# Causal mask as a matmul, the second trunk one head ahead, scores ahead of query chunks

## The chip, the core and the metric

The kernel runs on one core of a Trainium2 chip. Five engines work side by side from their own instruction queues and meet at semaphores: TensorE (PE, with its weight loads PEld), VectorE (DVE), ScalarE (ACT), GpSimd (POOL) and SyncE (SP). Transfers run on DMA engines; SyncE and GpSimd issue them. The metric is device time in microseconds (us). Before the change it is 1874.5 us, the median of three runs (1873.56 to 1874.55).

## What is computed

A decoder block on 512 tokens of width 1024, all in float32. First a trunk: a norm, a mixer of latent attention (8 heads, causal over blocks of 128) beside chunkwise retention (4 heads), then cross-attention to 256 memory tokens (4 heads). Then an expert layer, which is where most of the bytes are:

```python
q = (t @ w_pq).reshape(T, PEER_HEADS, 2, PEER_DKEY // 2)          # 8 heads
s = jnp.einsum('thpd,pkd->thpk', q, sub_keys)                     # 2 x 128 keys
top_s, top_i = lax.top_k(s, PEER_TOPK)                            # 16 of each half
best_s, best_c = lax.top_k(all 256 sums of pairs, PEER_TOPK)
expert = i1 * PEER_KEYS + i2
gate = jax.nn.softmax(best_s, axis=-1)
act = gelu(einsum('thkd,td->thk', u_experts[expert], t))
out = einsum('thk,thkd->td', gate * act, v_experts[expert])
```

Each token picks 16 experts for each of 8 heads, and for each of them one row of `u_experts` and one of `v_experts` (1024 floats each) are gathered.

## The kernel before

The tokens are four blocks of 128 (one token per partition). Two groups of two blocks, (0, 1) and (2, 3), go through the trunk one after the other. A "head" of the expert layer is one head of one block, so there are 32 heads, 8 per block; head 16 is the first of the second group. Each head has 33 steps (`HEAD_STEPS`): 16 dot products of a `u` row with the tokens on VectorE, one step in which ScalarE takes the gelu of the dots and VectorE forms `pick_w = acts * gate_scale * gate` (L1267), and 16 steps that add a weighted `v` row. The `v` steps are divided: `PE_SHARE` of them (8 or 11) go to TensorE as a product with a diagonal matrix that ScalarE builds from `pick_w` (L946, L529), the others to VectorE (L1275).

GpSimd gathers the rows one at a time and in order, 32 per head, 1024 in all (L1593). A row is 128 x 1024 floats. Before it issues one it waits for the head's expert numbers (`expert_ready`, written by VectorE at L1365) and until its buffer is free (`slot_free`). The buffers are a ring: 17 rows of their own; two of the residual stream, which may be used for gathers below row `X_UNTIL` = 300; six that hold the keys and values of the latent attention and join from row `KV_FROM` = 296, after the last attention; four that hold those of the cross-attention and join from `XKV_FROM` = 500.

The order of work is fixed when the program is built. Every engine's program goes through the same list of places (`places_of`), and `step_plan` spreads the expert steps over these places in proportion to shares (`SHARES`): the 16 heads of the first group over its own choose places, from the fourth on, and over the whole second trunk up to the third choose place of the second group; then `EARLY` = 8 heads over the second group's choose and late places; the last 8 heads run in a plain loop. At each `hook(g)` an engine executes its part of the place's steps. TensorE holds back the last `PE_LAG` = 5 steps.

In the choose phase (`"choose"`, four places per head) TensorE makes the queries of a head from a weight chunk (`columns_product`, two halves of 128 columns, L607), ScalarE empties them into SBUF (L899), TensorE makes the scores of the two blocks (L828), and VectorE picks the 16 best keys (`choose_keys`, L1327 to L1335) and the best pairs (`choose_pairs`, L1340 to L1365). ScalarE forms the gates from the best pairs (`gates`, L965 and L966). Pairs of a group's second block come later, at "late" places. On TensorE the order is: product of head h, then the scores of head h - 1 for both blocks, with three hooks after the first and one after the second. `choose_pairs` waits for the gates of its own head, inverts their sum (L1363), and then writes the expert numbers. SyncE loads the weight chunks into a ring of three (`w_ring`), each when the product three chunks before is done.

In the latent attention, TensorE makes a head's scores (L699), VectorE adds the causal mask to the last 128 columns in PSUM (L1405) and takes the maximum (L1408), ScalarE takes the exponential (L1061). In the first trunk's second block each head is followed by a product for the cross-attention's keys or values (L623, L632).

Of the kernel before, what the change touches and what calls it, by code (L numbers as in the profile page):

```python
# [45 lines left out]
X_UNTIL = 300  # L46
KV_FROM = 296
XKV_FROM = 500
# [10 lines left out]
FINAL_FROM = NBLK * PH - 2  # L59
LAG = 2  # L60
# [192 lines left out]
def step_plan():  # L253
# [11 lines left out]
    for g, blocks in enumerate(GROUPS):  # L265
# [6 lines left out]
        total = heads * HEAD_STEPS  # L272
        first = blocks[0] * PH * HEAD_STEPS
# [40 lines left out]
def build_trunk(nc, t, out, consts):  # L314
# [9 lines left out]
    with ExitStack() as ctx:  # L324
# [176 lines left out]
        def _(pe):  # L501
# [96 lines left out]
            def columns_product(g, kind, n, blocks, tag, src):  # L598
# [5 lines left out]
                for i in range(2):  # L604
# [4 lines left out]
                    ins.then_inc(tl.full[0], 1)  # L609
                release(g, kind, n, tl)  # L610
# [27 lines left out]
            for g, blocks in enumerate(GROUPS):  # L638
# [17 lines left out]
                for j, b in enumerate(blocks):  # L656
# [36 lines left out]
                    for h in range(H + LAG + 1):  # L693
                        if h < H:
                            if h % 4 == 0:
# [4 lines left out]
                                      start=True, stop=True).then_inc(tl.full[0], 1)  # L700
# [116 lines left out]
                for h in range(PH + 1):  # L817
                    if h < PH:
                        columns_product(g, "pq", h, blocks, ("pq", g), "f_t")
                        if h == 0:  # L820
                            hook(g)
                    if h >= 1:
                        for i in range(2):
                            pe.wait_ge(*tile(("pq", g), h - 1, i).free)
                        for j, b in enumerate(blocks):
                            tl = open_tile(("ps", h - 1, b))
                            for i in range(2):
                                ins = pe.matmul(tl.ap[:, i * KEYS:(i + 1) * KEYS],  # L828
                                                xq_t[:, (h - 1) % 2, i, j * P:(j + 1) * P], sk[:, i, :],
                                                start=True, stop=True)  # L830
                            ins.then_inc(tl.full[0], 1)
                            for _ in range(1 if j else 3):
                                hook(g)
# [56 lines left out]
        def _(act):  # L890
# [93 lines left out]
            for g, blocks in enumerate(GROUPS):  # L984
# [169 lines left out]
                for h in range(PH + 1):  # L1154
                    if h < PH:
                        for i in range(2):
                            tl = tile(("pq", g), h, i)
                            act.wait_ge(*tl.full)
                            empty(tl, xq_t[:, h % 2, i, 0:nb * P], tl.ap[:, 0:nb * P])
                        if h == 0:  # L1160
                            hook(g)
                    if h >= 1:
                        hook(g)
                        gates(h - 1, blocks[0])
                        for _ in range(nb + 1):
                            hook(g)
# [471 lines left out]
```

## Time and profile before

| | us |
|---|---|
| median of 3 runs | 1874.5 |
| profiled execution | 1873.32 |
| its span | 1870.2 |
| TensorE busy | 1299.2 |
| VectorE busy | 1306.0 |
| ScalarE busy | 400.4 |
| GpSimd busy | 1005.8 |

The span is the time from the first to the last instruction. 623 MB are moved in it, 538 of them by the gathers. The page of the profile gives each engine's busy time, 40 slices of the span, and groups of instructions with the idle time ahead of them and what ended it ("<-"). The trace behind it answers closer questions: busy times and DMA rate by stage, waits of one engine, single instructions in order of time.

### The profile page before, as it was taken

Reading aid. Unit: us, or ns where it says so; the run is one execution under the profiler, and the core shown is the slowest. Engines: PE = TensorE matmul, PEld = TensorE weight load, DVE = VectorE, ACT = ScalarE, POOL = GpSimd, SP = SyncE. Lnnn points to the kernel's source line nnn. Section 1 sums busy time; section 2 is a strip of 40 time slices with the busy share of each in tenths; the row PEclk is TensorE's granted clock in tenths of the full one; section 3 lists DMA queues with packets and bytes.
Section 4 is the critical chain, followed back from the end, with each engine's and each line's share of the span. In section 5 each row is a group of like instructions: output and inputs, shape, how many; then the busy total and the mean of one; then the engine's idle time right before and its main releaser. Section 6 shows DMA issues by size and latency. Waiting matters only on the chain.

```text
span 1870.2 us, 16659 instructions
## 1 busy us (share of the span) xinstructions
PE 1299.2 (69%) x4534; PEld 837.4 (45%) x4534; DVE 1306.0 (70%) x2774; ACT 400.4 (21%) x1029; POOL 1005.8 (54%) x1030
## 2 busy tenths in 40 slices
PE   7799899946667768798688897477565554454433
PEld 6588677824335334466455565243332222121111
DVE  1112312388888887777777777789779998977776
ACT  4422212211112423322213212112111121010201
POOL 0000000077654656766666774667767777777774
PEclk9799899978878878899899998797787777777777
DMA  6142332399987989999999999899989999999997
GB/s 210 51 145 104 119 113 70 134 376 420 384 290 264 347 339 362 419 389 413 420 421 420 420 420 404 334 378 419 419 339 380 403 404 401 410 420 420 420 420 305
DMA packets 166284, 623.10 MB, mean 333 GB/s; under 512 B 23216, under 2 KB 23472, under 8 KB 157232
## 3 DMA queue, kind: packets, MB, share of 16 engines
q0 software_dynamic: 147744, 537.99, 72.4%
q1 hardware_dynamic: 18448, 84.06, 11.9%
q8 instruction: 37, 0.61, 0.1%
q14 instruction: 55, 0.45, 0.1%
HBM read 619.88 MB, written 2.10 MB: 333 GB/s over the span
## 4 chain that ended last, share of the span: by engine, by line
PE 40%; DVE 40%; DMA 6%; issue 6%; POOL 4%; ACT 4%; POOLq 0%; DVEq 0%; ACTq 0%
DVE rows L1260 15%; PE psum L529 13%; PE psum L593 7%; PE psum L607 6%; PE psum L730 5%; DVE kv_space L1260 4%; DVE h_sb L1275 4%; DMA rows<-in_u_experts,expert 3%; POOL rows L1593 3%; PE psum L558 2%; PE psum L623 2%; DVE xkv_space L1260 2%; PE psum L632 1%; DVE psum L1275 1%; DMA kv_space<-in_v_experts,expert 1%
## 5 line engine op out<-in xcount | busy, mean ns | idle before, releaser
L1593 POOL DMA_INDIRECT rows<-in_u_experts,expert x371 | 374.8, 1010 | 568.9 <-DVE expert L1365 383.1
L529 PE MATMUL psum<-rows,diag 128*128 128x512 f32 x876 | 436.2, 648 | 243.1 <-ACT diag L946 191.9
L1260 DVE CUSTOM_DVE_ANT_0 rows<-rows,psum 128x1024 f32<-128x1024 f32 x371 | 434.1, 1218 | 12.9 <-DMA rows<-in_u_experts,expert 9.0
L1593 POOL DMA_INDIRECT rows<-in_v_experts,expert x371 | 352.0, 949 | 148.6 <-issue 85.7
L529 PEld LDWEIGHTS psum<-rows,diag 128*128 128x128 f32 x876 | 177.2, 209 | 474.8 <-issue 237.7
L607 PE MATMUL psum<-a_t,w_ring 128*128 128x256 f32 x768 | 175.5, 389 | 4.5 <-DVE a_t L1223 4.5
L607 PEld LDWEIGHTS psum<-a_t,w_ring 128*128 128x128 f32 x768 | 149.9, 196 | 29.9 <-issue 9.6
L529 PE MATMUL psum<-kv_space,diag 128*128 128x512 f32 x196 | 99.5, 655 | 75.5 <-ACT diag L946 51.9
L593 PE MATMUL psum<-w_ring,a_t 128*128 128x256 f32 (+1 forms) x704 | 150.5, 375 | 0.9 <-DVE a_t L1223 0.6
L1275 DVE SCALAR_TENSOR_TENSOR h_sb<-rows,pick_w,h_sb 128x1024 f32<-128x1024 f32 x110 | 141.3, 1285 | 4.7 <-DMA rows<-in_v_experts,expert 0.3
L593 PEld LDWEIGHTS psum<-w_ring,a_t 128*128 128x128 f32 x704 | 131.5, 192 | 21.3 <-issue 5.1
L1593 POOL DMA_INDIRECT kv_space<-in_u_experts,expert x89 | 91.2, 1024 | 56.0 <-DVE expert L1365 25.3
L730 PE MATMUL psum<-w_ring,a_t 128*128 128x256 f32 x512 | 115.2, 384 | 5.1 <-DMA w_ring<-in_w 5.1
L899 ACT ACTIVATE scratch<-psum 128x256 f32<-128x256 f32 (+3 forms) x80 | 36.5, 457 | 328.6 <-PE psum L607 200.3
L730 PEld LDWEIGHTS psum<-w_ring,a_t 128*128 128x128 f32 x512 | 97.6, 193 | 20.7 <-DMA w_ring<-in_w 6.1
L939 ACT ACTIVATE acts<-dots 128x16 f32<-128x16 f32 x32 | 6.9, 216 | 462.2 <-DVE dots L1260 462.0
L1260 DVE CUSTOM_DVE_ANT_0 kv_space<-kv_space,psum 128x1024 f32<-128x1024 f32 x89 | 104.7, 1218 | 1.6 <-DMA kv_space<-in_u_experts,expert 0.5
L946 ACT ACTIVATE diag<-cst,pick_w 128x128 f32<-128x128 f32 x304 | 96.7, 390 | 24.2 <-DVE pick_w L1267 19.7
L529 PE MATMUL psum<-xkv_space,diag 128*128 128x512 f32 x100 | 53.2, 675 | 66.5 <-ACT diag L946 44.1
L529 PEld LDWEIGHTS psum<-kv_space,diag 128*128 128x128 f32 x196 | 40.0, 211 | 129.0 <-ACT diag L946 76.5
L1593 POOL DMA_INDIRECT kv_space<-in_v_experts,expert x83 | 78.3, 944 | 25.3 <-issue 17.7
L1275 DVE SCALAR_TENSOR_TENSOR psum<-rows,pick_w,psum 128x1024 f32<-128x1024 f32 x42 | 54.2, 1290 | 29.0 <-DMA rows<-in_v_experts,expert 28.4
(166 smaller groups left out, 1594.0 us busy)
## 6 DMA issues: line engine op xcount, KB each, us to landing
w_ring<-in_w SPq DMA_DIRECT2D x70, 1024.0 KB, 7.6
rows<-in_u_experts,expert POOLq DMA_INDIRECT x371, 7.1
rows<-in_v_experts,expert POOLq DMA_INDIRECT x371, 8.2
w_ring<-in_w SPq DMA_DIRECT2D x4, 576.0 KB, 3.6
h_sb<-in_x SPq DMA_DIRECT2D x4, 512.0 KB, 5.9
out<-h_sb SPq DMA_DIRECT2D x4, 512.0 KB, 6.8
kv_space<-in_u_experts,expert POOLq DMA_INDIRECT x89, 9.8
kv_space<-in_v_experts,expert POOLq DMA_INDIRECT x83, 7.6
```

The lines of the kernel that those rows point to most:

```text
L529: ins = pe.matmul(banks[SUM_BANK + i][:, :], diag[:, (turn_no - 1) % DIAGS, :], ring[s][:, i * 512:(i + 1) * 512], start=start, stop=stop)
L558: ins = pe.transpose(tl.ap[0:rows_out, i * P:(i + 1) * P], src(i), ident)
L593: ins = pe.matmul(tl.ap[:, 0:width], a_t[:, c, j * P:(j + 1) * P], w[:, c, 0:width], start=c == 0, stop=c == DC - 1)
L607: ins = pe.matmul(tl.ap[:, 0:len(blocks) * P], w[:, c, i * P:(i + 1) * P], a_t[:, c, 0:len(blocks) * P], start=c == 0, stop=c == DC - 1)
L623: ins = pe.matmul(tl.ap[:, 0:MEM], w[:, c, i * P:(i + 1) * P], mem_t[:, c, :], start=c == 0, stop=c == DC - 1)
L632: ins = pe.matmul(tl.ap[:, 0:CW], mem_t[:, c, m * P:(m + 1) * P], w[:, c, :], start=c == 0, stop=c == DC - 1)
L730: ins = pe.matmul(tl.ap[:, half * CW:(half + 1) * CW], a_t[:, c, j * P:(j + 1) * P], w[:, c, :], start=c == 0, stop=c == DC - 1)
L899: nc.scalar.activation(dst, src, ACT.Copy, scale=scale).then_inc(tl.free[0], 1)
L946: nc.scalar.activation(diag[:, (turn_no - 1) % DIAGS, :], ident, ACT.Copy, scale=pick_w[:, k:k + 1]).then_inc(diag_ready, 1)
L1260: nc.vector.tensor_tensor_reduce(out=ring[s], in0=ring[s], in1=t_psum, scale=1.0, scalar=0.0, op0=ALU.mult, op1=ALU.add, accum_out=dots[:, ...
L1275: nc.vector.scalar_tensor_tensor(sums, ring[s], pick_w[:, k:k + 1], sums, ALU.mult, ALU.add).then_inc(dve_used, 1)
L1593: nc.gpsimd.indirect_dma_start(ring[s], None, table[0], bass.IndirectOffsetOnAxis(ap=expert[:, head, k:k + 1], axis=0)).then_inc(row_in[s] ...
```

## The change

- The causal mask becomes a second matmul into the same scores: identity times the mask, accumulated in PSUM. The addition on VectorE goes.
- `step_plan` moves `CARRY` = 33 steps, one head, from the first group's span to the second group's choose and late places; the three row numbers at which buffers leave and join the ring become smaller by 15 to 28.
- In the choose phase TensorE makes the scores of the first block, then the next head's queries with a hook between their halves and after them, then the scores of the second block. ScalarE empties one half ahead of the gates and the other after the next hook.
- The inversion of the gate sum moves from `choose_pairs` to the gelu step, with the wait for the gates; `choose_pairs` waits instead for the gates of the head before it, ahead of overwriting `best`.

```diff
-X_UNTIL = 300
-KV_FROM = 296
-XKV_FROM = 500
+X_UNTIL = 280
+KV_FROM = 281
+XKV_FROM = 472
+CARRY = 33
...
-        total = heads * HEAD_STEPS
-        first = blocks[0] * PH * HEAD_STEPS
+        total = heads * HEAD_STEPS + (CARRY if g + 1 == len(GROUPS) else 0) - (CARRY if g + 2 == len(GROUPS) else 0)
+        first = blocks[0] * PH * HEAD_STEPS - (CARRY if g + 1 == len(GROUPS) else 0)
...
                             pe.matmul(tl.ap[:, 0:(b + 1) * P], q_t[0:QK, h, :], k_mla[:, h, 0:(b + 1) * P],
-                                      start=True, stop=True).then_inc(tl.full[0], 1)
+                                      start=True, stop=False)
+                            pe.matmul(tl.ap[:, b * P:(b + 1) * P], ident, const("causal"),
+                                      start=False, stop=True).then_inc(tl.full[0], 1)
...
+                    if h == 0:
+                        columns_product(g, "pq", 0, blocks, ("pq", g), "f_t")
+                        hook(g)
+                        continue
+                    for i in range(2):
+                        pe.wait_ge(*tile(("pq", g), h - 1, i).free)
+                    for j, b in enumerate(blocks):
+                        tl = open_tile(("ps", h - 1, b))
+                        for i in range(2):
+                            ins = pe.matmul(tl.ap[:, i * KEYS:(i + 1) * KEYS],
+                                            xq_t[:, (h - 1) % 2, i, j * P:(j + 1) * P], sk[:, i, :],
+                                            start=True, stop=True)
+                        ins.then_inc(tl.full[0], 1)
+                        hook(g)
+                        if j == 0:
+                            if h < PH:
+                                columns_product(g, "pq", h, blocks, ("pq", g), "f_t", lambda: hook(g))
+                            else:
+                                hook(g)
                             hook(g)
...
+                for i in range(2):
+                    empty_queries(0, i)
+                hook(g)
+                for h in range(1, PH + 1):
+                    hook(g)
                     if h < PH:
+                        empty_queries(h, 0)
+                    gates(h - 1, blocks[0])
+                    hook(g)
+                    if h < PH:
+                        empty_queries(h, 1)
+                    for _ in range(nb):
                         hook(g)
...
                 elif step == TOPK:
+                    dve.wait_ge(soft_ready.sem, head + 1)
+                    link(nc.vector.reciprocal(gate_scale[:, head:head + 1], gate_sum[:, head:head + 1]))
                     dve.wait_ge(gelu_ready, head + 1)
...
+                if b * PH + h:
+                    dve.wait_ge(soft_ready.sem, b * PH + h)
                 link(nc.vector.max(best[:, 0:8], pairs))
...
-                dve.wait_ge(soft_ready.sem, b * PH + h + 1)
-                link(nc.vector.reciprocal(gate_scale[:, b * PH + h:b * PH + h + 1],
-                                          gate_sum[:, b * PH + h:b * PH + h + 1]))
...
-                        own = tl.ap[:, b * P:(b + 1) * P]
-                        link(nc.vector.tensor_tensor(own, own, const("causal"), ALU.add))
```

## Rows read from the trace of the kernel before

**Rows 1.** The page's 40 slices of the span (46.8 us each), rate of the transfers.

```profile
GB/s 210 51 145 104 119 113 70 134 376 420 384 290 264 347 339 362 419 389 413 420 421 420 420 420 404 334 378 419 419 339 380 403 404 401 410 420 420 420 420 305
```

**Rows 2.** Stages: length; busy us (instructions) of PE, PEld, DVE, ACT, POOL; clock; DMA share; GB/s.

```profile
376.87:577.00 200.13, 113.28 (x350) 68.01 (x351) 176.33 (x497) 30.67 (x84) 134.60 (x133) 0.77 0.96 373
577.00:725.00 148.00, 114.55 (x378) 67.04 (x377) 123.95 (x272) 49.80 (x134) 82.35 (x86) 0.85 0.84 307
...
800.00:900.00 100.00, 89.70 (x393) 68.40 (x392) 77.64 (x142) 26.54 (x57) 60.94 (x64) 0.98 1.00 403
900.00:1152.00 252.00, 207.54 (x749) 141.28 (x748) 198.10 (x339) 52.75 (x129) 179.33 (x180) 0.91 1.02 420
1152.00:1250.00 98.00, 70.57 (x236) 44.00 (x235) 71.28 (x185) 18.91 (x48) 53.18 (x55) 0.86 0.89 351
...
1350.00:1425.00 75.00, 45.24 (x120) 23.71 (x121) 64.27 (x162) 15.73 (x40) 48.50 (x50) 0.78 0.92 350
1425.00:1557.00 132.00, 69.46 (x149) 29.82 (x147) 121.43 (x259) 24.08 (x69) 101.16 (x102) 0.77 1.01 400
```

**Rows 3.** Timeline up to the first gather: start us, us, engine, line, operation [idle <-releaser].

```profile
352.62 14.05 PE L607 MATMUL psum<-a_t,w_ring 128*128 128x256 f32 x64 [1.49 <-DVE a_t L1223]
...
359.86 0.38 ACT L899 ACTIVATE scratch<-psum 128x256 f32<-128x256 f32 x1 [3.07 <-PE psum L607]
...
366.51 1.05 PE L828 MATMUL psum<-sk,scratch 128*128 128x128 f32 x8
...
367.22 0.50 DVE L1327 MAX8 key_s<-psum 128x8 f32<-128x128 f32 x2 [11.22 <-PE psum L828]
...
375.55 0.16 DVE L1363 RECIPROCAL gate_scale<-gate_sum 128x1 f32<-128x1 f32 x1
...
376.87 1.07 POOL L1593 DMA_INDIRECT rows<-in_u_experts,expert  x1 [376.42 <-DVE expert L1365]
```

**Rows 4.** VectorE's groups by line and shape: busy us, mean ns | idle before.

```profile
L1260 DVE CUSTOM_DVE_ANT_0 rows<-rows,psum 128x1024 f32<-128x1024 f32 x371 | 434.1, 1218 | 12.9 <-DMA rows<-in_u_experts,expert 9.0 <-DVE mix L1506 0.4 <-DVE h_sb L1249 0.4
L1275 DVE SCALAR_TENSOR_TENSOR h_sb<-rows,pick_w,h_sb 128x1024 f32<-128x1024 f32 x110 | 141.3, 1285 | 4.7 <-DMA rows<-in_v_experts,expert 0.3
...
L1405 DVE TENSOR_TENSOR psum<-psum,cst 128x128 f32<-128x128 f32 x32 | 9.6, 299 | 68.6 <-PE psum L699 68.3
```

**Rows 5.** Timeline, first trunk's second block, one head of the latent attention.

```profile
114.83 0.60 PE L699 MATMUL psum<-kv_space,scratch 96*128 96x256 f32 x2
...
115.53 0.30 DVE L1405 TENSOR_TENSOR psum<-psum,cst 128x128 f32<-128x128 f32 x1 [6.58 <-PE psum L699]
...
115.62 7.14 PE L623 MATMUL psum<-rows,w_ring 128*128 128x256 f32 x32
```

**Rows 6.** The query products' line: duration ns min/median/max.

```profile
L607 PE MATMUL psum<-a_t,w_ring x768: 378/380/766, 267.1 to 1374.9; 128*128 128x256 f32 x192
```

**Rows 7.** Waits of GpSimd, 1100 to 1250: us in total, times, longest.

```profile
POOL kv_space L1593 <- DVE expert L1365: 25.3, 1, 25.3
...
POOL rows L1593 <- DVE expert L1365: 6.7, 1, 6.7
```

**Rows 8.** Timeline, VectorE: second choose phase begins; tokens of the last block.

```profile
1160.46 0.50 DVE L1327 MAX8 key_s<-psum 128x8 f32<-128x128 f32 x2 [3.62 <-PE psum L828]
...
1557.67 1.29 DVE L1312 SCALAR_TENSOR_TENSOR psum<-h_sb,rstd,g_rows 128x1024 f32<-128x1024 f32 x1
```

**Rows 9.** Waits of VectorE for scores, 376.87 to 577, then 1152 to 1557.

```profile
DVE key_s L1327 <- PE psum L828: 13.3, 3, 5.6
...
DVE key_s L1327 <- PE psum L828: 43.0, 7, 10.9
```

**Rows 10.** Timeline, VectorE starts on two blocks' scores of one head.

```profile
470.82 0.50 DVE L1327 MAX8 key_s<-psum 128x8 f32<-128x128 f32 x2
...
485.81 0.49 DVE L1327 MAX8 key_s<-psum 128x8 f32<-128x128 f32 x2
```

**Rows 11.** Waits of the whole span, GpSimd for TensorE's sums.

```profile
POOL rows L1593 <- PE psum L529: 86.6, 68, 9.0
```

More of the change, by code:

```diff
@@ L596, in rows_product, with columns_product @@
                 release(g, kind, n, tl)
-            def columns_product(g, kind, n, blocks, tag, src):
+            def columns_product(g, kind, n, blocks, tag, src, between=None):
                 w = weights(g, kind, n)
@@ L609, in columns_product @@
                     ins.then_inc(tl.full[0], 1)
+                    if between and i == 0:
+                        between()
                 release(g, kind, n, tl)
@@ L817, in _ @@
                 for h in range(PH + 1):
-                    if h < PH:
-                        columns_product(g, "pq", h, blocks, ("pq", g), "f_t")
-                        if h == 0:
-                            hook(g)
[L822 to L833, printed above, removed]
+                    if h == 0:
[17 more added lines that the diff above has]
+                                hook(g)
+                            hook(g)
             for _ in range(PH * (len(GROUPS[-1]) - 1)):
@@ L1153, in _, with empty_queries @@
                 hook(g)
-                for h in range(PH + 1):
-                    if h < PH:
[L1156 to L1162, printed above, removed]
+                def empty_queries(h, i):
+                    tl = tile(("pq", g), h, i)
+                    act.wait_ge(*tl.full)
+                    empty(tl, xq_t[:, h % 2, i, 0:nb * P], tl.ap[:, 0:nb * P])
+                for i in range(2):
[3 more added lines that the diff above has]
+                    hook(g)
+                    if h < PH:
+                        empty_queries(h, 0)
[4 more added lines that the diff above has]
+                    for _ in range(nb):
                         hook(g)
-                        gates(h - 1, blocks[0])
-                        for _ in range(nb + 1):
-                            hook(g)
             for _ in range(PH * (len(GROUPS[-1]) - 1)):
```

## The prediction

> **What bounds the kernel now.** I read the slices of the page first, then a table by stage, then the waits of the engines in the stages that the table singles out. The slices [rows 1] show three regimes: some 120 GB/s until slice 8, then a dip to 264 to 390, then long runs at 420. No stage passes 421, so I take 420 GB/s as the rate of a kernel that is limited by its gathers. One gathered row is 128 x 1024 floats, 0.524 MB, thus 1.25 us at that rate; 1024 of them must be moved. After the first gather the time is therefore made of bytes at 420, which this change leaves alone, and of time lost below 420. The loss of a stage is its length times (1 - GB/s / 420) [rows 2]:
>
> - choose phase of the first group, 377 to 577: 200.1 x 47/420 = 22.4 us
> - start of the second trunk, 577 to 725: 148 x 113/420 = 39.8 us
> - 800 to 900: 4.0 us; 900 to 1152: nothing, the transfers are the bound
> - 1152 to 1250: 98 x 69/420 = 16.1 us
> - 1350 to 1425: 12.5 us; 1425 to 1557: 6.3 us
>
> That is 101 us. The change can win in two ways: an earlier first gather (nothing is gathered before 376.9) and less loss. A VectorE or TensorE microsecond saved between 900 and 1152 buys nothing.
>
> **Part 1, the first gather.** Before it, the scores of the first head stand on TensorE behind the 7 us product of the second. The timeline [rows 3] shows it: two products run from 352.62 for 14.05 us, the scores start at 366.51 behind them, VectorE has waited 11.2 us, and 9.65 us after VectorE starts (367.22) POOL issues the first gather. With the scores ahead of the product, they can go as soon as ScalarE has emptied the first head's second query half: 359.86 + 0.38 = 360.2. VectorE then starts at about 360.9: 6.3 us earlier. The reciprocal ahead of the expert numbers (0.16 us at 375.55, some 0.2 with its hand-over) leaves this chain too. Gain 6.5 us.
>
> **Part 2, the mask.** On VectorE 32 additions of 299 ns go [rows 4]. In their place TensorE gets 32 products of 128 x 128 floats. Their nearest row is the scores' own: eight instructions, four products, take 1.05 us, 0.26 us each [rows 3]. In the first trunk's second block TensorE never rests: each head's score (114.83) is followed by a 7.1 us memory product (115.62), and VectorE's addition and maximum lie beside it [rows 5]. There eight masks cost 8 x 0.26 = 2.1 us. In the first block 0.33 us of VectorE and 0.26 us of TensorE are exchanged in one chain; I take zero. The bounds for the 16 masks of the first trunk are 16 x (0.26 - 0.33) = -1 and 16 x 0.38 = +6 us (0.378 us is the shortest single matmul that the product's row has [rows 6]). I take +2. In the second trunk TensorE has spare time between 577 and 725 (114.6 of 148 busy), VectorE less (124); 8 x 0.33 = 2.6 us of VectorE go there. The first gather thus comes 6.5 - 2 = 4.5 us earlier.
>
> **Part 3, one head carried.** The steps of the first group are spread by shares: 31.9 on its own choose places, 104.1 on the second trunk, 136.0 in all. 528 steps become 495. The choose places keep 124 - 8 = 116 steps and the stage from 577 to 725 loses about 5 of 80. The second group's choose and late places hold 297 steps instead of 264.
>
> What this removes is plain in POOL's waits [rows 7]: it stood 25.3 us, and 6.7 us for the next head, because all 512 rows of the first group had been issued before the first expert numbers of the second were written. With one head left over there are 32 rows x 1.25 = 40 us to gather while those numbers are made; 40 is more than 25.3 + 6.7. The 16.1 us of that stage fall to about 2: gain 14.
>
> What it costs: the stretch from 1160.46 to 1557.67, 397 us by the two rows [rows 8], must hold one more head on VectorE: 16 x 1.22 + 5 x 1.29 = 26 us [rows 4]. Before, it used 256 rows x 1.25 + 8 weight chunks x 2.5 = 340 us of transfer (a chunk is 128 x 2048 floats), 57 us less than its length; the three losses there sum to 35, so the run-ahead of the buffers covered about 22. After, transfers want 288 x 1.25 + 20 = 380. VectorE's length is 397 + 26 minus the waits that part 4 takes. Of 43.0 us of waiting for scores [rows 9] I take 20 as gone: 403. That leaves 23 us, which the same 22 us of run-ahead cover. So the 12.5 + 6.3 us of the later stages fall to about 3, gain 16. Together the two are 30 us, of which I book 29. The new buffer limits (280, 281, 472) are moved by 15 to 28 rows, about what the carried steps shift; I book zero, and if a buffer came free too late POOL would show a wait on it.
>
> **Part 4, the order in the choose phase.** VectorE waited 13.3 us for scores in the first choose phase and 43.0 us in the second [rows 9]. Moving the 7 us product behind the first block's scores takes it from a stretch where VectorE has only one place (some 5 us of steps) to one where it has three places and the pairs: 15 us from 470.82 to 485.81 [rows 10], which is one of the short ones. But the second block's scores now stand behind the product, so part of the waiting moves there. Bounds: all 13.3 gone, or 8 waits of 7 us, 56, come instead. I take 8 us gained in the first phase. With 8 steps fewer (6.6 us) it shortens by 15 us, while its gathers need 8 x 1.25 = 10 us less: loss down by 5. For 577 to 725 I take 1.
>
> The other pieces: a reciprocal of 0.16 us per head moves to the gelu product and costs the same there; ScalarE's gate sum is a head old by then. The new wait ahead of the pair maxima asks for the preceding head's gates; behind it stand that head's pairs and all later VectorE steps, and after them POOL, but it asks for something a whole head old: zero. ScalarE now waits for a query half between the stretches of its gelu and diagonal work, so up to 3.5 us of TensorE stand ahead of diagonals, and expert sums come later. That matters: POOL waited 86.6 us in the run for buffers that these sums hold [rows 11]. Bounds: zero, where the half is done before ScalarE comes to it, and 8 x 3.5 = 28 us in the first phase; ScalarE stood waiting far more than it worked (30.7 of 200 us busy [rows 2]), so I take 2. POOL and SyncE issue the same DMAs. For 800 to 1152 I add 2 us of loss, because the second trunk's work now meets 6% fewer gathers there and TensorE was 89.7 of 100 us busy.
>
> **Sum.** -4.5 (first gather) - 5 - 1 (first choose phase, second trunk's start) + 2 (diagonals) - 29 (second choose phase) + 2 (800 to 1152) = -35.5 us. The profiled execution took 1873.3 us (span 1870.2), so 1837.8; the median of the runs is 1.2 above that: 1839.
>
> **Rivals.**
>
> 1. *Slower: the second block's scores behind the product.* If VectorE arrives at them early, it waits at each. Price, with w us of such waiting per head: 8w in the first phase and 8w in the second, whose run-ahead is already spent in part 3. The gain of 35.5 is used up at 16w = 35.5, w = 2.2 us beyond the share that I already left in; at w = 3 the kernel is at 1839 + 48 = 1887, at w = 5 at 1919. For it: the burst of expert sums (11 of 17 steps on TensorE) can fall between the two scores, as in the 10.9 us wait. Against: TensorE is busy in only 113 of 200 us there, and the products were already in that queue.
> A mechanism that would raise w: a product's single matmul took 380 ns in the median and up to 766 [rows 6], which fits the granted clock of 0.77 in this stage [rows 2], a mix of 1.2 and 2.4 GHz. A half issued after an idle stretch could then take 7 instead of 3.5 us.
> The Trainium skill (TensorE: Matmul & The Clock Gate, section "HAM oscillation — how this bites in real kernels") says that short bursts of matmuls broken by waits fall back to half clock each time. By that rule the split into halves is a cost: w = 3.5, an estimate of 1895 us. The trace agrees that both levels occur; the median shows that most of the unsplit product ran at the upper one.
> 2. *The carried head does not fit.* All 43 us of waiting remain; the last stretch needs 423 us against 380, 22 covered, 21 lost instead of 35. Then part 3 brings 14, not 29, and the sum is -20.5: 1854. For it: VectorE is busy 121 of 132 us from 1425 on [rows 2]. Against: seven waits of up to 10.9 us have the moved product behind at least four of them.
> 3. *The second trunk cannot run ahead.* TensorE is at 90% from 800 to 900 [rows 2]; if it is the bound there, the 16 rows that this stretch no longer carries save nothing: 16 x 1.25 = 20 us less gain, 1859. Against: 207.5 of 252 after 900.
> 4. *More is won.* The loss of the first two stages, 62 us, falls by a further 20: 1819. Against: carrying a head takes rows from exactly there.
> 5. *The change doesn't do what it says:* the 25.3 us wait stays because trunk and experts shift together. Without the 16.1 - 2 us of that stage it gives 1853, and 1860 if the later stages gain only half.
>
> **How the numbers follow.** Forecast (1822 to 1850) 0.58; rival 1 0.08; rivals 2 and 3 0.18 together; rival 4 0.08; rival 5 0.08. For 8 in 10 the range goes from 1816 to 1864: it leaves out rival 1, the far end of 4 and a little of 3 and 5. A measurement of this kernel tells 0.2%, 3.7 us. Slower is rival 1, 0.08. Within: 0.03, where rivals 3 and 5 meet a w of some 1 us. Faster by more than that: the rest, 0.89.
>
> **What would show it.** The first gather at 372, not 377. POOL without the 25.3 us wait, and GB/s near 420 from 800 on. VectorE's waits for scores at first blocks gone, those at second blocks no longer than before. The loss of 577 to 725 about as large as now. Wrong would be: the second choose phase longer than 1.25 us per row allows, with long waits at second blocks, or a new POOL wait on kv_space or xkv_space.

## The result, and the profile after

The changed kernel takes 1896.9 us (median of 4 runs, 1896.17 to 1897.35), the one before 1874.0 beside it. The ratio is 1.0123, 95% interval 1.0106 to 1.0141: 22.9 us slower, where 35.5 us less were forecast. The profiled span is 1895.5 us (before 1870.2).

The slices of the page, rate of the transfers, 47.4 us each [rows 1]:

```profile
GB/s 207 67 142 108 97 111 89 155 416 381 381 350 190 391 277 360 347 385 406 351 421 419 415 402 419 406 338 400 398 332 391 398 393 407 420 419 420 420 419 302
```

Slices 13 to 20 (190, 391, 277, 360, 347, 385, 406, 351) are the first two thirds of the second trunk. Before, they held 264, 347, 339, 362 and then 389 to 420; now the rate drops to 190 and 277 and is still at 351 in slice 20. The slices behind look much as they did.

The same by stage, columns as in [rows 2] (PE, PEld, DVE, ACT, POOL, clock, DMA share, GB/s). The borders are the changed kernel's own: last scores of the first group, the ends of the two blocks' latent attention, the last retention, the cross-attention's end, the first and last scores of the second group, the last block's tokens:

```profile
557.00:694.00 137.00, 99.98 (x341) 61.84 (x341) 113.64 (x255) 47.41 (x128) 72.94 (x74) 0.82 0.82 311
694.00:790.00 96.00, 75.59 (x252) 43.65 (x252) 60.35 (x102) 30.14 (x68) 57.77 (x60) 0.82 0.89 342
790.00:912.00 122.00, 100.57 (x396) 72.94 (x394) 82.65 (x154) 26.72 (x59) 71.27 (x72) 0.91 0.94 373
912.00:1060.00 148.00, 124.79 (x451) 86.06 (x450) 105.99 (x182) 33.68 (x82) 94.41 (x97) 0.92 0.99 398
1060.00:1155.00 95.00, 73.86 (x279) 51.15 (x278) 67.60 (x120) 18.53 (x46) 64.53 (x65) 0.93 1.01 409
1155.00:1440.00 285.00, 180.42 (x542) 103.57 (x541) 242.38 (x603) 50.33 (x131) 196.91 (x197) 0.81 0.98 382
1440.00:1575.00 135.00, 78.87 (x167) 33.41 (x166) 124.77 (x257) 27.36 (x73) 103.80 (x103) 0.80 1.01 391
```

Length times (1 - GB/s / 420) is the loss of a stage, as in the prediction. I worked it out for every kernel between the same events of its own profiled execution, from the first scores on: C is the first choose phase, T the second trunk, R all that follows. (e11's profiled execution was 6.7 us below its median, so its row does not add up to the median.)

| kernel | median us | ratio to before | C | T | R | span less C, T, R |
|---|---|---|---|---|---|---|
| before | 1874.0 | 1 | 28 | 45 | 50 | 1748 |
| changed | 1896.9 | 1.0123 | 24 | 77 | 49 | 1745 |
| e1: carry alone | 1907.7 | 1.0185 | 29 | 78 | 48 | 1751 |
| e2: all but the carry | 1852.6 | 0.9897 | 26 | 42 | 36 | 1745 |
| e3: scores' order alone | 1858.4 | 0.9921 | 27 | 45 | 38 | 1746 |
| e4: mask alone | 1874.5 | 1.0006 | 29 | 45 | 50 | 1748 |
| e5: old row numbers | 1896.5 | 1.0121 | 25 | 77 | 48 | 1745 |
| e6: 17 steps, spread | 1891.2 | 1.0095 | 27 | 70 | 48 | 1743 |
| e7: 33 from choose places | 1864.4 | 0.9957 | 29 | 50 | 41 | 1746 |
| e8: 33 from behind the attention | 1882.4 | 1.0047 | 26 | 67 | 45 | 1745 |
| e9: 17 from choose places | 1903.5 | 1.0148 | 22 | 88 | 44 | 1748 |
| e10: e7, one head into the loop | 1863.3 | 0.9938 | 29 | 49 | 38 | 1746 |
| e11: e8, fewer sums on TensorE | 1869.4 | 0.9963 | 26 | 49 | 42 | 1744 |
| e12: reciprocal alone | 1870.9 | 0.9979 | 29 | 41 | 49 | 1750 |
| e13: changed, fewer sums | 1884.0 | 1.0055 | 27 | 66 | 45 | 1746 |
| e14: e2, fewer sums late | 1849.1 | 0.9872 | 25 | 41 | 37 | 1743 |
| e15: e2, fewer sums early | 1847.3 | 0.9871 | 24 | 38 | 37 | 1746 |

The last column is nearly one number, 1743 to 1751. That follows from the way it is made: all these kernels gather the same rows, so it holds the time before the first scores (360 to 369 us) and the same bytes at 420 GB/s. The table explains nothing by itself; it says in which stage the transfers fell below 420. The changed kernel won 3 us in C, next to nothing in R, and lost 33 us in T (44.7 to 77.3). That its first scores come 6.3 us sooner is in the last column.

Where the 33 us are: the second trunk's first block lost 35.6 us in its attention (before 39.5), the second block 17.8 (1.5), the retention 13.7 (4.2), and what follows 10.3 (0). GpSimd's waits in the second trunk, 557 to 1155 of the changed kernel (us in total, times, longest):

```profile
POOL rows L1607 <- PE psum L530: 56.7, 26, 22.9
POOL rows L1607 <- DVE h_sb L1292: 32.8, 7, 7.2
POOL rows L1607 <- DVE dots L1275: 19.9, 40, 5.9
POOL h_sb L1607 <- PE psum L530: 14.9, 2, 14.6
POOL kv_space L1607 <- DVE dots L1275: 9.9, 9, 5.1
```

Together 134 us. In the kernel before the same five were 103 us (48.9, 20.3, 27.9, 2.6 and 3.4), none above 9.0 us. Two are new and long. One of 14.6 us ends at 584.8, behind a 16.4 us run of the group's first products (L594), in a stage that loses no more than before. The other, of 22.9 us, stands in the stage that lost 16 us more. Here it is, GpSimd and TensorE in order of time:

```profile
687.26 0.94 POOL L1607 DMA_INDIRECT rows<-in_u_experts,expert  x1 [0.30 <-issue]
711.05 0.95 POOL L1607 DMA_INDIRECT rows<-in_u_experts,expert  x1 [22.85 <-PE psum L530]
712.77 0.93 POOL L1607 DMA_INDIRECT rows<-in_u_experts,expert  x1 [0.76 <-DVE dots L1275]
714.01 0.94 POOL L1607 DMA_INDIRECT rows<-in_u_experts,expert  x1 [0.31 <-PE psum L530]
```

```profile
679.75 5.46 PE L530 MATMUL psum<-rows,diag 128*128 128x512 f32 x8 [0.96 <-ACT diag L955]
...
691.29 2.82 PE L717 MATMUL psum<-kv_space,probs_t 128*128 128x64 f32 x12
698.21 6.88 PE L673 MATMUL psum<-w_ring,probs 128*128 128x384 f32 x12 [0.65 <-issue]
704.93 3.60 PE L681 MATMUL psum<-w_ring,probs 128*128 128x512 f32 x8
708.36 10.46 PE L530 MATMUL psum<-rows,diag 128*128 128x512 f32 x24
```

The weights of a head are ready at 679, TensorE adds two of its `v` rows (four instructions each), and then has no expert step for 23 us: the end of the first block's attention and the second block's projections (L673, L681) stand ahead in its program. The other `v` rows sit in their buffers, and GpSimd stands. In the kernel before, the sums of the head at this point came ahead of the projections (L670; the sums are L529):

```profile
698.39 7.09 PE L529 MATMUL psum<-rows,diag 128*128 128x512 f32 x16
...
710.40 3.60 PE L529 MATMUL psum<-rows,diag 128*128 128x512 f32 x8
722.06 6.99 PE L670 MATMUL psum<-w_ring,probs 128*128 128x384 f32 x12 [0.65 <-issue]
...
739.73 5.42 PE L529 MATMUL psum<-rows,diag 128*128 128x512 f32 x12 [1.84 <-ACT diag L946]
```

TensorE has no expert step for 25.7 us there either (714.0 to 739.7), but no gather waits for a sum meanwhile: between 711 and 740 GpSimd's longest wait is 2.7 us. What differs is which step stands at the stretch.

A stall is not caught up. Behind it the issues follow each other every 1.24 us (712.77, 714.01), which is what a row takes at 420 GB/s.

### The profile page after: what moved, and what is told of

The parts are those of the page before. It is cut to its first block and busy times, and to the rows that moved or that the text cites. A ratio compares the mean times of both kernels' runs of the same rounds, so it can differ in the third digit from the quotient of the medians.

```text
span 1895.5 us, 16741 instructions
## 1 busy us (share of the span) xinstructions
PE 1307.9 (69%) x4598; PEld 849.4 (45%) x4598; DVE 1294.5 (68%) x2742; ACT 401.6 (21%) x1030; POOL 1012.6 (53%) x1030
## 5 line engine op out<-in xcount | busy, mean ns | idle before, releaser
L1607 POOL DMA_INDIRECT rows<-in_u_experts,expert x381 | 388.1, 1019 | 585.0 <-DVE expert L1381 369.9
L1275 DVE CUSTOM_DVE_ANT_0 rows<-rows,psum 128x1024 f32<-128x1024 f32 x381 | 445.8, 1217 | 14.4 <-DMA rows<-in_u_experts,expert 10.5
L1607 POOL DMA_INDIRECT rows<-in_v_experts,expert x357 | 342.6, 960 | 132.5 <-issue 86.4
L530 PE MATMUL psum<-kv_space,diag 128*128 128x512 f32 x208 | 104.7, 646 | 76.4 <-ACT diag L955 53.7
L594 PE MATMUL psum<-w_ring,a_t 128*128 128x256 f32 (+1 forms) x704 | 152.9, 379 | 4.7 <-ACT a_t L922 4.4
L594 PEld LDWEIGHTS psum<-w_ring,a_t 128*128 128x128 f32 x704 | 133.2, 194 | 26.8 <-issue 9.4
L1292 DVE SCALAR_TENSOR_TENSOR h_sb<-rows,pick_w,h_sb 128x1024 f32<-128x1024 f32 x105 | 135.0, 1286 | 4.6 <-DVE expert L1381 0.3
L1607 POOL DMA_INDIRECT kv_space<-in_v_experts,expert x94 | 88.9, 946 | 39.0 <-issue 18.3
L1607 POOL DMA_INDIRECT kv_space<-in_u_experts,expert x80 | 82.0, 1025 | 40.8 <-issue 20.4
L1275 DVE CUSTOM_DVE_ANT_0 kv_space<-kv_space,psum 128x1024 f32<-128x1024 f32 x80 | 94.2, 1217 | 3.0 <-DMA kv_space<-in_u_experts,expert 1.6
L1422 DVE TENSOR_REDUCE top<-psum 128x1 f32<-128x128 f32 (+3 forms) x32 | 15.7, 490 | 85.5 <-PE psum L704 83.2
```

The lines of the kernel that those rows point to most:

```text
L530: ins = pe.matmul(banks[SUM_BANK + i][:, :], diag[:, (turn_no - 1) % DIAGS, :], ring[s][:, i * 512:(i + 1) * 512], start=start, stop=stop)
L594: ins = pe.matmul(tl.ap[:, 0:width], a_t[:, c, j * P:(j + 1) * P], w[:, c, 0:width], start=c == 0, stop=c == DC - 1)
L1275: nc.vector.tensor_tensor_reduce(out=ring[s], in0=ring[s], in1=t_psum, scale=1.0, scalar=0.0, op0=ALU.mult, op1=ALU.add, accum_out=dots[:, ...
L1292: nc.vector.scalar_tensor_tensor(sums, ring[s], pick_w[:, k:k + 1], sums, ALU.mult, ALU.add).then_inc(dve_used, 1)
L1422: link(nc.vector.tensor_reduce(top[:, k:k + 1], tl.ap[:, 0:(b + 1) * P], AX.X, ALU.max, negate=True), mla_top)
L1607: nc.gpsimd.indirect_dma_start(ring[s], None, table[0], bass.IndirectOffsetOnAxis(ap=expert[:, head, k:k + 1], axis=0)).then_inc(row_in[s] ...
```

## The experiments

Theory A: the price of the carry goes with the number of steps taken out of the second trunk, which TensorE and VectorE bound. Theory D: with other steps per place, the borders between heads (where `u` steps end and the `v` sums begin, and where a block's sum is taken) fall elsewhere among the trunk's places, before stretches in which TensorE executes no expert step.

**e1, the carry and its row numbers on the kernel before.** Edit: the first two hunks of the diff.

> The kernel before with only the carried head and the three row numbers. Theory A (the second trunk's own work, not its gathers, sets its length, so a carried head only moves 32 rows behind it): the first scores of the second group still start within 10 us of 1160, the gathers lose some 20 us between 725 and 950, and the kernel is slower than before, 1890 to 1905 us. Theory B (the reordered scores and half products are what costs): the carried head alone gains, 1845 to 1862 us, with first scores of the second group near 1125. Theory C (the mask costs): the same as B.

1907.72 us, 1.0185 (1.0168 to 1.0202): 34 us slower, 3 us above theory A's band; theories B and C, by which the carry alone gains, fall. T is 33 us larger (45 to 78).

**e2, everything but the carry.** Edit: without these two hunks.

> The changed kernel without the carried head and with the old row numbers: mask, order of scores and reciprocal only. Theory A: faster than before by the earlier first gather (6.5 us) and a little more, 1855 to 1870 us; the 25 us wait of GpSimd for expert numbers is back. Theory B: slower than before, 1885 us or more. Theory C: 1880 to 1890 us.

1852.55 us, 0.9897 (0.988 to 0.9913), 21 us faster and 2 us below theory A's band. So the carry costs 44 us in this setting. Four stages of its second trunk, from the last scores of the first group on, and its second choose phase with the late places:

```profile
568.00:708.00 140.00, 113.71 (x387) 67.75 (x386) 117.05 (x259) 46.66 (x127) 78.10 (x80) 0.88 0.84 314
708.00:800.00 92.00, 76.82 (x269) 44.10 (x270) 64.94 (x102) 31.38 (x69) 66.92 (x67) 0.89 1.02 413
800.00:911.00 111.00, 92.09 (x370) 66.70 (x368) 88.46 (x168) 26.14 (x57) 70.83 (x73) 0.95 1.00 401
911.00:1060.00 149.00, 125.45 (x451) 85.52 (x452) 112.28 (x193) 36.11 (x87) 103.45 (x105) 0.90 1.02 420
...
1148.00:1409.00 261.00, 181.82 (x547) 104.32 (x545) 222.71 (x573) 47.76 (x123) 182.08 (x183) 0.85 0.98 390
1409.00:1536.00 127.00, 65.64 (x132) 27.79 (x132) 117.04 (x247) 24.09 (x69) 97.12 (x99) 0.74 1.02 407
```

Against 311, 342, 373 and 398 in the changed kernel the trunk holds 314, 413, 401 and 420 GB/s.

**e3, the order of scores and halves alone; e4, the mask alone; e12, the move of the reciprocal alone.** Edits: the hunks of the diff that carry them, on the kernel before.

> The kernel before with only the scores ahead of the query product and the product in halves. Theory A: first gather at 370, 1855 to 1868 us. Theory B: VectorE's waits for the second block's scores outweigh that, 1885 us or more. A third way: the waits only change places and the time is 1868, the first gather's 6.5 us and nothing else.

> The kernel before with only the causal mask as a matmul. Theory A and B: within 4 us of before, first gather 1 to 2 us later. Theory C: slower by 8 to 22 us.

> The kernel before with the reciprocal of the gate sums alone moved to the product that uses it. The scores' order alone took 15 us off, the mask none, and all parts but the carry together 21 us. If the parts add up, this one takes about 6 us off: 1866 to 1869 us. If the rest of the 21 us comes from parts acting together, 1871 to 1876 us.

1858.43 us (0.9921, 0.9905 to 0.9938), 1874.46 us (1.0006, 0.9994 to 1.0019) and 1870.91 us (0.9979, 0.9966 to 0.9992). The order brings 15 us, the mask nothing, the reciprocal 4, a little less than the 6 expected and between the two bands given for it. 15 + 0 + 4 = 19 of e2's 21: the parts nearly add up. 12 of the order's 15 us are in R.

**e5, the changed kernel with the old row numbers** (300, 296, 500). **e6, half the carry** (`CARRY = 17`, row numbers 290, 288, 486).

> The changed kernel with the carried head but the old row numbers 300, 296, 500. Theory N (leaving and joining buffers 15 to 28 rows earlier starves the ring): 1855 to 1875 us. Theories A and D (the carried head itself): 1893 to 1905 us, since buffers that join later can only lose a little.

> The changed kernel with 17 carried steps instead of 33 and row numbers 290, 288, 486. Without the carried head 1852.6, with it 1896.9. Theory A (every carried row costs, because the second trunk takes its own time): half of the 44 us, 1870 to 1880. Theory D (what costs is where the borders of heads and the change of token block fall among the second trunk's places, at 33 in the retention, where TensorE is fullest): not proportional, the block change still falls near the end of the attention (264 of 511 steps, place 70 of 136), 1845 to 1862.

1896.47 us (1.0121, 1.0089 to 1.0153): the row numbers cost nothing. 1891.22 us (1.0095, 1.0061 to 1.0129): half a carry costs 38.6 us over e2, the whole 44.3. Both expectations for e6 missed: theory A's 1880 by 11 us, which speaks against a price per step, and theory D's 1862 by 29. D's band rested on the change of the token block, which does stay near the attention's end in e6 (head 8 begins at the first place of the retention).

**e7, the whole carry taken from the first choose places, e9, half of it so, and e8, the whole taken behind the second trunk's attention.** In e7 each place of the trunk keeps the number of steps it has without a carry; because 33 steps are exactly one head, its borders also fall where they did. In e9 the number is kept and the borders shift by half a head. In e8 both are kept up to the attention's end. The row numbers follow the shift (268, 264, 468 in e7; 284, 285, 484 in e9; 300, 296, 476 in e8). The edit of e7 and e9 (e8's does the same from the attention's end on):

```diff
             upto = round(total * seen / whole)
+            if g + 2 == len(GROUPS):
+                own = sum(share for gg2, _, share in where if gg2 == g)
+                upto = round((total + CARRY) * seen / whole - CARRY * min(1.0, seen / own))
```

> The changed kernel with the 33 carried steps taken from the first group's choose places alone, so that the second trunk's places hold as many steps as without the carry, and each border of heads falls on the same place; row numbers 268, 264, 468. Theory A: the second trunk is as long as without the carry, the first choose phase loses some 15 us of gathers and the second wins the 25 us wait back, 1848 to 1862. Theory D: the change of token block comes one head later, inside the retention, so slower than without, 1865 to 1890.

> The changed kernel with 17 carried steps instead of 33, all taken from the places of the first choose phase; each place of the second trunk holds as many steps as without a carry, so the borders of its heads fall half a head elsewhere among these places. Without a carry the changed kernel took 1852.6 us, with 33 steps carried in this same way 1864.4 us. Theory A (the price goes with the number of steps that are taken out of the trunk): half of the 12 us, 1858 us, between 1853 and 1864. Theory D (the price comes from where the heads' borders fall among TensorE's long stretches of trunk work): 1868 to 1890 us, with a wait of GpSimd or VectorE for TensorE's sums by the border of the token blocks and a retention over 115 us instead of 111.

> The changed kernel with the 33 carried steps taken only from the second trunk's places behind its attention, so that up to there everything stands as without the carry and the change of token block stays at the attention's end; row numbers 300, 296, 476. Theory A: the part behind the attention keeps its length and moves 32 rows less, 1890 to 1905. Theory D: the retention is back at 111 us, 1860 to 1880.

e7: 1864.41 us (0.9957, 0.9941 to 0.9972), between the bands of A and D. e9: 1903.46 us (1.0148, 1.0127 to 1.0169), above the 1890 at which theory D's expectation ended. e8: 1882.41 us (1.0047, 1.003 to 1.0065), again between the two. Nothing carried 1853, half a head 1903, a whole head 1864, with the same number of steps at every trunk place: here not the amount decides, but where the borders fall. That is theory D's cause, though not its sizes, and theory A's "between 1853 and 1864" falls.

`step_plan` says which border. Head 6 begins among the places of the second block's projections (the second pair of `pre` places) in the changed kernel, e1, e6 and e9, and in none of before, e2, e7 and e8. That block's attention loses 17.8, 15.8, 12.7 and 19.5 us in the first four, and 1.5, 1.5, 3.0 and 1.8 us in the others. The change of the token block is not it: in e7 it stands deeper in the retention than in the changed kernel (its fourth place, not its second), and the retention loses 6.7 us against 5.0 in e2.

e9's two long waits stand at the projections of the first and of the second block; GpSimd, then TensorE around the first of them:

```profile
602.28 1.02 POOL L1610 DMA_INDIRECT h_sb<-in_u_experts,expert  x1 [25.92 <-PE psum L533]
...
716.85 1.02 POOL L1610 DMA_INDIRECT rows<-in_u_experts,expert  x1 [17.89 <-PE psum L533]
```

```profile
588.84 1.33 PE L562 MATMUL psum<-cst,mix 128*128 128x128 f32 x5 [13.77 <-DVE mix L1407]
590.82 5.50 PE L676 MATMUL psum<-w_ring,probs 128*128 128x384 f32 x12 [0.65 <-issue]
596.16 3.60 PE L684 MATMUL psum<-w_ring,probs 128*128 128x512 f32 x8
599.59 1.88 PE L533 MATMUL psum<-h_sb,diag 128*128 128x512 f32 x4
```

Here TensorE even idled 13.8 us ahead of the projections, while the sums stood behind them in its program. ScalarE had made the first four diagonals by 581 (L958), so for the last 8 us of this idle time the order of TensorE's program, not a lack of its time, held the buffers. e8, with the borders kept up to the attention's end, loses 25 us more than e2 in T, all of it behind the attention (8.8, 3.6, 14.1 and 3.2 against 4.8 in all). There its places hold fewer steps and its borders move as well, so it doesn't separate theory A from D.

**e10, e7 with `EARLY = 7`:** the second choose and late places hold 8 heads again, the loop one more.

> The kernel with 33 steps carried out of the first choose places alone (1864.4 us), with one head fewer planned for the second choose phase and one more for the loop behind it, so that the choose phase and the late places hold 8 heads again. Theory S (GpSimd's wait for expert numbers in the second choose phase was slack, the phase is bound by the work of TensorE and VectorE for the heads planned in it): choose and late places come back to about 261 + 127 us, the loop is about 40 us longer, 1865 to 1875 us in all. Rival (the wait was a real loss, which the carried rows fill): the choose phase keeps its shorter time and the loop gains, about 1846 us.

1863.3 us (0.9938, 0.9919 to 0.9958), beside 1864.4 of e7, 2 us under the band I gave. The choose phase went from 285 to 259 us. The mark behind the late places now includes one head of the loop (319 us / 8 = 40): 163 - 40 = 123 us against 136. The head costs the same in either place; GpSimd's wait was slack that the carried rows did not turn into time.

**e11, e8 with 6 instead of 8 of each head's rows on TensorE for heads 8 to 14; e13, the changed kernel with 6 for heads 4 to 14; e14, e2 with 6 for heads 8 to 14; e15, e2 with 8 instead of 11 for heads 0 to 6.** Only `PE_SHARE` is edited:

```diff
-PE_SHARE = (11,11,11,11,11,11,11,8,8,8,8,8,8,8,8,11, ...
+PE_SHARE = (11,11,11,11,6,6,6,6,6,6,6,6,6,6,6,11, ...
```

> The kernel with 33 steps carried out of the places behind the second trunk's attention (1882.4 us), with 6 instead of 8 of the rows of each of the heads 8 to 14 multiplied on TensorE, VectorE taking those 14 rows. Theory A' (behind the attention the second trunk is bound by TensorE, so that taking rows out of it shortens it by TensorE's 1.75 us a sum): the part behind the attention is up to 14 x 1.75 = 24 us shorter, 1860 to 1875 us. Rival (VectorE or the trunk's own chain binds it): VectorE has some 18 us more to do, 1882 us or up to 1895.

> The changed kernel (1896 us) with 6 instead of 11 or 8 of the rows of heads 4 to 14 multiplied on TensorE; VectorE takes the others. Theory T (the second trunk's stalls are TensorE's: it comes late to its sums, so that buffers come free late and GpSimd starts transfers late): GpSimd's wait of 22.9 us at the end of the second block's attention shrinks below 10 us, the transfers lost between the first scores and the last keys go from 51 us to about 25, and the time is 1865 to 1880 us. Rival B (the stall is the change of the token block itself, a chain through the projections whatever number of sums stand beside it): 1890 to 1900 us, the wait stays near 20 us, or VectorE's rows make it slower.

> All of the change but the carried head (1852.6 us), with 6 instead of 8 of the rows of heads 8 to 14 multiplied on TensorE. Behind the attention this kernel has no transfers to win in its second trunk (GB/s is at 420 there), so theory T expects no gain from it: 1850 to 1856 us; with the carry the same edit gave 13 us. If the gain with the carry came from VectorE's and TensorE's shares alone and not from the carry's stalls, this one gains about as much: 1838 to 1845 us.

> All of the change but the carried head (1852.6 us), with 8 instead of 11 of the rows of heads 0 to 6 multiplied on TensorE. The transfers lose 60 us there in the first choose phase and the second block's attention. If TensorE's sums bind these two stages (theory T), about 21 x 1.75 = 37 us of TensorE's work less gives 10 to 30 us: 1823 to 1843 us. If VectorE binds them, its 21 more rows of 1.22 us make it 5 to 25 us longer: 1858 to 1878 us.

e11: 1869.42 us (0.9963, 0.9947 to 0.9979), 13 us less than e8 and inside theory A''s band. The stage behind the retention, 906 to 1059, in e8 and then in e11:

```profile
906.00:1059.00 153.00, 120.47 (x435) 83.84 (x436) 99.93 (x171) 33.51 (x81) 90.77 (x92) 0.88 0.95 372
```

```profile
906.00:1059.00 153.00, 124.01 (x485) 90.75 (x484) 122.06 (x206) 35.83 (x83) 103.44 (x106) 0.93 1.02 413
```

VectorE does 22 us more there and the transfers are nearly back at 420.

e13: 1883.97 us (1.0055, 1.0034 to 1.0077), 13 us less than the changed kernel and between the two expectations. Behind the attention the loss falls (13.7 + 7.7 to 4.0 + 4.3), but in the two blocks' attention it does not (53 to 57 us), and the long wait stays. GpSimd, VectorE and TensorE of e13:

```profile
722.00 0.95 POOL L1607 DMA_INDIRECT rows<-in_u_experts,expert  x1 [19.79 <-PE psum L530]
```

```profile
711.66 1.28 DVE L1292 SCALAR_TENSOR_TENSOR h_sb<-rows,pick_w,h_sb 128x1024 f32<-128x1024 f32 x1
```

```profile
715.88 3.60 PE L681 MATMUL psum<-w_ring,probs 128*128 128x512 f32 x8
719.31 5.31 PE L530 MATMUL psum<-rows,diag 128*128 128x512 f32 x12
```

The row of VectorE is the last of its ten `v` rows of the head, done at 713; yet GpSimd goes on only at 722, after TensorE's sums begin at 719. The ring is taken in order, so one row that waits for TensorE holds all behind it. For this stall theory T of that run (too many sums) fell; for the loss behind it, it stood.

e14: 1849.12 us (0.9872, 0.984 to 0.9905), e15: 1847.31 us (0.9871, 0.9837 to 0.9905). Fewer sums bring 3 and 5 us without the carry; the two intervals overlap e2's. e14 lies 1 us below the band that expected no gain. e15 misses both of its bands: 10 to 30 us less did not come, nor 5 to 25 more. T and C fell by 5 together. Its 21 rows go from TensorE to VectorE, so the run can't tell relief of the one from load of the other; it gives no sign that TensorE's sums alone bind these stages. Both beat the kernel before and the changed one, as e2 does.

## Why the prediction was wrong, step by step

- **First gather, -4.5: the mechanism held, a little more came.** VectorE starts on the scores at 360.95 (360.9 forecast) and GpSimd at 370.39 [rows 3]:

```profile
360.16 0.68 PE L832 MATMUL psum<-sk,scratch 128*128 128x128 f32 x4 [0.58 <-issue]
...
360.95 0.50 DVE L1344 MAX8 key_s<-psum 128x8 f32<-128x128 f32 x2 [5.13 <-PE psum L832]
...
370.39 1.07 POOL L1607 DMA_INDIRECT rows<-in_u_experts,expert  x1 [369.93 <-DVE expert L1381]
```

  The mask, put at +2, cost nothing (e4).
- **First choose phase, -5:** C fell by 3. Of the 8 us of waiting for scores that were to go, 2 went (below).
- **Start of the second trunk, -1, and 800 to 1152, +2: this step failed, and it alone turns the sign.** T rose by 33 us. I costed the trunk by busy shares and by the number of rows, and treated 33 fewer steps as a thinner load. The plan spreads them, so every border moves by up to one head against the places, and one lands where TensorE has no expert step for 23 us. In its stage the loss grew by 16 us. In the retention and behind it, it grew by 20 us more, and fell by 4 in the first block. Of the 20, e13 won 13 back with fewer sums on TensorE: there its amount of work counts too, as in rival 3. But rival 3 only took 20 us off a gain, where a loss came. [rows 11] held a hint: 86.6 us of waits for TensorE's sums, 9.0 at most. In the changed kernel the sum is little more, the longest wait far more:

```profile
POOL rows L1607 <- PE psum L530: 92.3, 74, 22.9
```

- **Second choose phase, -29: this step failed too.** GpSimd's waits of 25.3 and 6.7 us for expert numbers [rows 7] are gone, as forecast. But R stayed (50 to 49); the order alone takes R to 38 (e3), and the carry gives nothing on top (e2 36, e7 41, e10 38). Between the first and last scores GpSimd now waits for buffers instead, on `kv_space` too, which the prediction had named as a sign of being wrong:

```profile
POOL rows L1607 <- PE psum L530: 15.8, 20, 4.4
POOL kv_space L1607 <- PE psum L530: 9.5, 9, 3.0
...
POOL rows L1607 <- DVE dots L1275: 8.5, 21, 2.4
...
POOL kv_space L1607 <- DVE dots L1275: 4.7, 6, 2.3
POOL xkv_space L1607 <- DVE dots L1275: 3.4, 5, 2.2
POOL xkv_space L1607 <- PE psum L530: 2.5, 4, 1.6
```

  That is 44 us of such waits where the kernel before had 27 us beside its 32. The stretch of [rows 8], 397 us, became 420 us (285 + 135) instead of the 403 forecast; rival 2 had said 423. The extra head took 27 us of VectorE (367 us busy, 340 in e2), the 26 forecast. What the sum for the stretch lacked is VectorE's wait for TensorE's sums at the end of a token block:

```profile
DVE h_sb L1317 <- PE psum L530: 14.9, 2, 9.5
```

  Before it was 3.2 us, once. The 9.5 us stand at 1222, where block 1 ends, a head later among the choose places than before (1188, without a wait). With this wait the prediction's sum for the stretch gives 397 + 27 - 18 + 12 = 418 us. The run-ahead, 22 us that the prediction counted on again, shrank as well: before, GpSimd issued 282 rows in the stretch, 26 more than the 256 counted for its heads, and now 298, 10 more than 288. Nine rows of the carried head had been issued when it began, and 19 instead of 26 were ahead at its end.

  So of the prediction's two numbers there, 14 and 16, the first counted a wait of a producer as time on the path, and the second left out a wait and counted run-ahead that was partly spent. VectorE is busy 87% of the stretch, 86% before and 88% in e2, and e10's choose phase is 26 us shorter with a head less: the wait for numbers was the front end of a stage that the heads' own work paces.
- **Waiting for scores: 20 of 43.0 us gone held for the second group (43.0 to 24.7), 8 of 13.3 failed for the first (to 11.0)** [rows 9]. The second group:

```profile
DVE key_s L1344 <- PE psum L832: 24.7, 6, 11.5
```

  Five of the six waits, 23.0 us, now stand at second blocks, which is rival 1's place: w was 2.9 us there (23.0 / 8), less than the waits at first blocks that it replaced. Its clock mechanism did not show: the halves' matmuls took 379 ns in the median, 635 at most, beside 380 and 766 [rows 6].
  The Trainium skill (TensorE: Matmul & The Clock Gate, section "HAM oscillation — how this bites in real kernels") says that bursts broken by waits fall back to half clock; by it the prediction had its estimate of 1895 us. The trace does not agree for these halves: the time came out near 1895 by another cause, as their median and e3's gain with the same halves show.
- **Diagonals, +2, and the new row numbers, 0:** e5 bears out the second. No run shows the first by itself; e3 gained 15 us with the split in it.

The sum by what was measured: -3.3 (C) + 32.6 (T) - 0.4 (R) - 3.6 (the last column, the earlier start in it) = +25.3, the difference of the spans.

What stays open: how much of the 20 us in the retention and behind it comes from borders and how much from TensorE's amount of work; no run separates the two. The retention is 123 us long in the changed kernel and 111 in e2. VectorE's wait where the first token block ends is not the difference: 5.5 us in the changed kernel's retention, 5.8 in e2, at the attention's end. A version in which TensorE executes its held steps ahead of the projections was not tried.

## What to carry to other kernels

When a fixed program spreads background work over the places of a foreground, moving any amount of it shifts where its phases meet the foreground's long stretches: write down which step stands at each such stretch before and after, and move whole periods (here 33 steps out of one phase) rather than a spread share. Even that was no gain here: e7 is 12 us behind e2. A wait of the engine that issues transfers is a gain only if the engines that use the rows have room for more in that stage; compare their busy share with and without. Where kernels move the same bytes, a table of time lost below the full rate by stage says in one look which stage a change helped or hurt.

## What the runs showed of the hardware

One core held 420 GB/s of gathers and weight chunks for 252 us on end (900 to 1152 of the kernel before [rows 2]), and no slice of either page passes 421. GpSimd issued a row of 0.524 MB each 1.24 us when nothing held it (0.94 us and a 0.30 us gap), which is 423 GB/s, just the transfers' own pace, so that in these traces a stall is not made up behind it. That adding a mask of 128 x 128 on TensorE instead of VectorE made no measurable difference (1.0006, 0.9994 to 1.0019) was a surprise beside the +2 I had put.
